# A depthwise conv of 31 taps: quarter-width column tiles on TensorE for some chunks, VectorE for the others

**Profiler page.** The page is one execution under the profiler, slowest core; times in us unless marked ns, Lnnn a source line. Parts: engine busy times, 40 slices in busy tenths (PEclk is TensorE's granted clock), DMA queues, the critical chain, the costliest instruction groups (busy, mean ns, idle before and its releaser), DMA issues.

```text
span 1236.8 us, 19429 instructions; the slowest of 8 cores (1226.3 to 1236.8 us)
## 1 busy us (share of the span) xinstructions
PE 1123.6 (91%) x6514; PEld 540.2 (44%) x6514; DVE 666.7 (54%) x1064; ACT 521.8 (42%) x984; POOL 464.5 (38%) x413
## 2 busy tenths in 40 slices
PE   1598998689999999888999999899999998979995
PEld 0354554334455555433444444444444444424442
DVE  0310214346687777544699687455997885430002
ACT  3134783243546413433546314435464134146500
POOL 5124636156213236636312337474122355420011
PEclk9998998799999999898999999899999999979998
DMA  9997687379889999784788787673798544423421
GB/s 178 199 174 124 109 163 128 80 192 197 158 156 158 179 194 183 228 193 148 172 183 174 173 187 224 221 224 107 168 264 216 173 150 175 150 89 136 152 86 68
DMA packets 40640, 205.13 MB, mean 166 GB/s; under 512 B 4016, under 2 KB 4400, under 8 KB 26544
## 3 DMA queue, kind: packets, MB, share of 16 engines
q0 software_dynamic: 20160, 76.62, 40.5%
q1 hardware_dynamic: 20384, 127.28, 30.3%
HBM read 237.58 MB, written 45.34 MB: 229 GB/s over the span
## 4 chain that ended last, share of the span: by engine, by line
PE 76%; DVE 5%; DMA 5%; POOL 5%; ACT 4%; issue 4%; POOLq 0%; DVEq 0%; SPq 0%; ACTq 0%
PE ps L680 18%; PE ps L701 18%; PE ps L448 6%; PE ps L588 6%; PE ps L657 4%; PE ps L538 4%; PE ps L566 4%; PE ps L533 4%; PE ps L636 3%; DMA ring<-wblk 2%; DMA xT<-xin 2%; PE ps L613 2%; POOL accN L1678 2%; ACT dgp L1363 2%; PE ps L519 1%
## 5 line engine op out<-in xcount | busy, mean ns | idle before, releaser
L1005 DVE SCALAR_TENSOR_TENSOR ps<-aext,cw_sb,ps 128x512 f32<-128x512 bf16 x552 | 368.8, 750 | 5.0 <-PE ps L448 4.8
L680 PE MATMUL ps<-s_t,ring 128*128 128x512 bf16 x1024 | 231.4, 382 | 3.3 <-ACT s_t L1340 1.9
L701 PE MATMUL ps<-r2f,ring 128*128 128x512 bf16 x1024 | 223.1, 379 | 0.0
L1678 POOL TENSOR_TENSOR accN<-accN,tq 128x512 f32<-128x512 f32 x84 | 107.2, 1277 | 265.4 <-ACT tq L1323 253.0
L680 PEld LDWEIGHTS ps<-s_t,ring 128*128 128x128 bf16 x1024 | 98.6, 98 | 122.2 <-issue 10.1
L1654 POOL DMA_DIRECT2D ring<-wblk x72 | 52.8, 735 | 263.4 <-PE ps L680 76.7
L701 PEld LDWEIGHTS ps<-r2f,ring 128*128 128x128 bf16 x1024 | 99.7, 98 | 119.2
L1323 ACT ACTIVATE tq<-xT 128x512 f32<-128x512 f32 x84 | 52.1, 627 | 221.3 <-DVE xT L1143 184.7
L588 PE MATMUL ps<-h,ring 128*128 128x512 bf16 x512 | 127.0, 406 | 12.9 <-DVE modT L909 3.7
L448 PE MATMUL ps<-aext,dgp 128*128 128x512 bf16 x440 | 111.9, 386 | 4.8 <-POOL dgp L1688 4.2
L1491 ACT ACTIVATE ps<-ps 128x512 f32<-128x512 f32 x128 | 74.7, 584 | 84.7 <-PE ps L680 84.7
(11 more groups left out here) (159 smaller groups left out, 1374.0 us busy)
## 6 DMA issues: line engine op xcount, KB each, us to landing
ring<-wblk POOLq DMA_DIRECT2D x72, 1024.0 KB, 13.9
ring<-wscr SPq DMA_DIRECT2D x68, 1024.0 KB, 6.2
wscr<-ring SPq DMA_DIRECT2D x32, 1024.0 KB, 10.8
xT<-xin SPq DMA_DIRECT2D x8, 1024.0 KB, 13.0
yo<-xT SPq DMA_DIRECT2D x12, 512.0 KB, 3.2
yo<-xT SPq DMA_DIRECT2D x8, 256.0 KB, 2.2
ncs_old<-sconv SPq DMA_DIRECT2D x1, 1664.0 KB, 18.3
xT<-shist POOLq DMA_DIRECT2D x4, 272.0 KB, 35.8
```

What stands on the lines that cost most here:

```text
L680: m = pe.matmul(psum[b][:, 0:NT], lhsT=wcol(slot, k, jj), rhs=s_t[:, k, :], start=k == 0, stop=k == 7)
L701: m = pe.matmul(psum[b][:, 0:NT], lhsT=slot[:, k * 128:(k + 1) * 128], rhs=r2f[:, k * 512:(k + 1) * 512], start=k == 0, stop=k == 31)
L1005: dve.scalar_tensor_tensor(out=ps[:, 0:NT], in0=aext[:, j, k:k + NT], scalar=cw[:, j, k:k + 1], in1=ps[:, 0:NT], op0=ALU.mult, op1=ALU.add ...
L1678: pool.tensor_tensor(out=accN[:, :], in0=accN[:, :], in1=tq[i % 2][:, :], op=ALU.add).then_inc(s["pool_acc"], 1)
```

**Starting point.**

| | before |
|---|---|
| median of 3 runs, us | 1244.5 (1242.56 to 1245.45) |
| profiled execution, us | 1238.35 (span of its slowest core 1236.8) |
| TensorE (PE) busy | 1123.6 us, 91% of the span |
| VectorE (DVE) busy | 666.7 us, 54% |
| ScalarE (ACT) busy | 521.8 us, 42% |
| GpSimd (POOL) busy | 464.5 us, 38% |
| chain that ended last | PE 76%, DVE 5%, DMA 5%, POOL 5%, ACT 4%, issue 4% |
| granted TensorE clock, 8 cores | 0.964 to 0.972 |

**Computes.**

```python
CONV_W = 31
h = (_rms(x) * (1.0 + sc1) + sh1).astype(dt)
z = h @ w_in
a_val, a_gate, u, ga, gb = jnp.split(z, ...)
a = a_val * jax.nn.sigmoid(a_gate)
a_ext = jnp.concatenate([conv_hist.astype(dt), a], axis=1)
conv = lax.conv_general_dilated(
    a_ext, conv_w[:, None, :].astype(dt), window_strides=(1,), padding='VALID',
    dimension_numbers=('NWC', 'WIO', 'NWC'), feature_group_count=D_CONV) + conv_b
cn = ((cf - mu) * lax.rsqrt(var + EPS) * ln_g + ln_b).astype(dt)   # layer norm over channels
o_a = jax.nn.silu(cn) @ w_conv_out
# pooling branch o_b from u; then
m = jax.nn.sigmoid(ga) * o_a + jax.nn.sigmoid(gb) * o_b
x = x + (g1 * (m @ w_out)).astype(dt)
h2 = (_rms(x) * (1.0 + sc2) + sh2).astype(dt)
x = x + (g2 * jnp.square(jax.nn.relu(h2 @ w_ff1)) @ w_ff2).astype(dt)
```

**Change tried.** In tile 0 all 8 chunks, and in tiles 1 to 3 the chunks 6 and 7, are now wholly on TensorE in another form. Sixteen transfers of ScalarE's queue copy the chunk's `aext` into a buffer `rep`: for each of four groups of 32 channels, four copies of its rows, each shifted by one token, stand on the 128 partitions. A 128x32 matrix then does four taps of 32 channels, so a chunk takes 8 rounds of 4 matmuls of 128x32, the four of a round writing the four quarters of the PSUM partitions. GpSimd builds the 32 matrices of a chunk in one operation. The chunks 0 to 5 of tiles 1 to 3 are wholly on VectorE, 31 taps each, in pairs. The sample's conv of tile 0 is done on VectorE by eight products and eight sums over the taps. ScalarE no longer builds diagonals. The conv of tile 0 moves from stages A, U and G to U and G alone, one chunk after every second group.

```diff
@@ constants and slot schedule
-T_PE = 8
...
+PE_CONV = [(0, j) for j in range(NCH)] + [(t, j) for t in range(1, NTILES) for j in (6, 7)]
+
+CONV_ORDER = [tuple(range(NCH))] + [(6, 7, 0, 1, 2, 3, 4, 5)] * (NTILES - 1)
+
+
+def cf_count(t, j):
+    return 8 * t + CONV_ORDER[t].index(j) + 1
...
     rates = [("A", 7, 3.46, 0.5), ("F1", 32, 1.73, 0.97), ("F2", 32, 1.73, 0.85), ("U", 8, 1.73, 0.95), ("G", 8, 1.73, 0.8)]
     slots = [(s, i, us * r) for s, n, us, r in rates for i in range(n)]
-    n_dve = CW - T_PE
-    taps, pairs, done, credit = {}, {("A", 0): 0}, 0, 0.0
+    total = 3 * 2 * CW
+    taps, done, credit = {}, 0, 0.0
     for s, i, got in slots:
-        if done >= 4 * 2 * n_dve:
-            taps[s, i] = 0
-            continue
         credit += got
         n = 0
-        while credit > 0 and done < 4 * 2 * n_dve:
...
+        while credit > 0 and done < total:
+            if s == "A" and i + 2 < 2 * (done // (2 * CW)) + 2:
+                credit = 0.0
+                break
             done += 1
             n += 1
             credit -= 0.75
         taps[s, i] = n
-    taps["end", 0] = 4 * 2 * n_dve - done
-    evict, total = {}, 0
+    taps["end", 0] = total - done
+    evict, so_far = {}, 0
     for s, i, got in slots:
-        total += taps[s, i]
+        so_far += taps[s, i]
         p = len(evict)
-        if p < 3 and total >= 2 * n_dve * (p + 1) + 4:
+        if p < 2 and so_far >= 2 * CW * (p + 1) + 4:
             evict[s, i] = p
-    return taps, pairs, evict
-TAPS, PAIRS, EVICT = conv_slots()
...
@@ buffers
+        tqn = sb("tqn", [128, 5 * NT])
+        tq = [tqn[:, i * NT:(i + 1) * NT] for i in range(2)]
+        tn = [tqn[:, i * NT:(i + 1) * NT] for i in range(2, 5)]
...
-        dgp = [sb(f"dgp{i}", [128, T_PE, 128], BF16) for i in range(2)]
+        wq = [sb(f"wq{i}", [128, 32, 32], BF16) for i in range(2)]
...
+        sct = xT[1][:, NCH * NS * AWS // 2:NCH * NS * AWS // 2 + 4 * NS * HC]
+        rep_t0 = [tqn[:].bitcast(BF16)[:, i * 4 * AR:(i + 1) * 4 * AR].rearrange("p (q x) -> p q x", x=AR) for i in range(2)]
+        rep_cf = [cf[:].rearrange("p c n -> p (c n)").bitcast(BF16)[:, i * 4 * AR:(i + 1) * 4 * AR].rearrange("p (q x) -> p q x", x=AR) for i in range(2)]
...
@@ tensor_program
-            def conv_pe(t, j):
-                b = 4 + (j % 3 if t == 0 else j % 4)
+            def conv_pe(u):
+                t, j = PE_CONV[u]
+                b = 4 + j % 4
+                if t == 0:
+                    if j >= 4:
+                        q.wait_ge("act_cf", cf_count(0, j - 4))
+                else:
+                    q.wait_ge("act_cf", cf_count(t - 1, j if t == 1 else j - 4))
                 bank_at["conv", t, j] = b
-                if b in bank_free:
...
+                q.wait_ge("pool_wq", u + 1)
+                q.wait_ge(f"rep{u % 2}", 256 * (u // 2 + 1))
+                a = (rep_t0 if t == 0 else rep_cf)[u % 2]
+                for g in range(8):
+                    for c in range(4):
+                        m = pe.matmul(psum[b][32 * c:32 * c + 32, 0:NT], lhsT=wq[u % 2][:, 4 * g + c, :], rhs=a[:, c, 4 * g:4 * g + NT], start=g == 0, stop=g == 7)
+                m.then_inc(s["pe_conv"], 1)
...
             def conv_slot(t, stage, i):
-                if t > 0 and (stage, i) in PAIRS:
...
+                if 0 < t < NTILES and stage == "F1" and i in (3, 5):
+                    conv_pe(PE_CONV.index((t, 6 + i // 5)))
...
             def hook_A0(j):
-                if j == 3:
-                    conv_pe(0, 0)
                 if j == 5:
                     mod_half(G1, 0)
-                    conv_pe(0, 1)
-                    conv_pe(0, 2)
                 if j == 7:
                     mod_half(G1, 1)
-                    conv_pe(0, 3)
             def hook_U0(j):
+                if j % 2 == 1:
+                    conv_pe(j // 2)
                 if j == 3:
                     mod_half(SC2, 0)
-                    conv_pe(0, 4)
                 if j == 7:
                     mod_half(SC2, 1)
-                    conv_pe(0, 5)
             def hook_G00(j):
-                if j == 0:
-                    conv_pe(0, 6)
+                if j % 2 == 1:
+                    conv_pe(4 + j // 2)
...
@@ vector_program
             def taps(t, count):
                 for _ in range(count):
-                    done = n["tap"] - 184 * (t - 1)
...
+                    done = n["tap"] - 6 * CW * (t - 1)
+                    p, r = divmod(done, 2 * CW)
+                    k, j = r // 2, 2 * p + r % 2
+                    b = 4 + j % 4
+                    if k == 0:
+                        q.wait_ge("act_cf", cf_count(t, j + 4 if p == 1 else j - 4) if p > 0 else cf_count(t - 1, j + 4))
+                        q.wait_ge("dve_a", 8 * t + j + 1)
+                        bank_at["conv", t, j] = b
+                        dve.tensor_scalar(out=psum[b][:, 0:NT], in0=aext[:, j, 0:NT], scalar1=cw[:, j, 0:1], scalar2=None,
+                                          op0=ALU.mult).then_inc(s["dve_tap"], 1)
                     else:
                         q.wait_ge("dve_tap", n["tap"] - 1)
-                    ps = psum[bank_at["conv", t, j]]
-                    dve.scalar_tensor_tensor(out=ps[:, 0:NT], in0=aext[:, j, k:k + NT], scalar=cw[:, j, k:k + 1], in1=ps[:, 0:NT],
-                                             op0=ALU.mult, op1=ALU.add).then_inc(s["dve_tap"], 1)
+                        dve.scalar_tensor_tensor(out=psum[b][:, 0:NT], in0=aext[:, j, k:k + NT], scalar=cw[:, j, k:k + 1], in1=psum[b][:, 0:NT],
+                                                 op0=ALU.mult, op1=ALU.add).then_inc(s["dve_tap"], 1)
                     n["tap"] += 1
+            def s_conv(u):
+                hf, tt = divmod(u, 4)
+                cc = slice(4 * hf, 4 * hf + 4)
+                o = sct.rearrange("p (c n k) -> p c n k", n=NS, k=HC)
+                q.wait_ge("in_cw", 16)
+                q.wait_ge("dve_saes", 2 * hf + 2)
+                step(dve.tensor_tensor(out=o, in0=aes[:, cc, :, tt:tt + HC], in1=cw[:, cc, 0:HC].unsqueeze(2).to_broadcast([128, 4, NS, HC]), op=ALU.mult))
+                step(dve.tensor_reduce(out=v4(cfs[:])[:, cc, :, tt], in_=o, op=ALU.add, axis=AX.X))
+            def s_conv_end():
+                q.wait_ge("in_vec", 16)
+                o = sct[:, 0:NCH * NW].rearrange("p (c n) -> p c n", n=NW)
+                step(dve.tensor_tensor(out=v4(o), in0=aes[:, :, :, HC:HC + LS], in1=cw[:, :, HC:CW].unsqueeze(3).to_broadcast([128, NCH, NS, LS]), op=ALU.mult))
+                step(dve.tensor_tensor(out=cfs[:], in0=cfs[:], in1=o, op=ALU.add))
+                dve.tensor_tensor(out=cfs[:], in0=cfs[:], in1=vecs[:, CONV_B, :].unsqueeze(2).to_broadcast([128, NCH, NW]),
+                                  op=ALU.add).then_inc(s["dve_scf"], 1)
...
             def hook_U0(j):
+                if j in (0, 1, 2, 4):
+                    s_conv((0, 1, 2, 4).index(j))
                 if j == 3:
                     mod_half(SC2, 0)
                 if j == 7:
                     mod_half(SC2, 1)
             def hook_G00(j):
+                if j % 2 == 1:
+                    s_conv(4 + j // 2)
...
@@ scalar_program
+            def conv_rep(u):
+                t, j = PE_CONV[u]
+                q.wait_ge("dve_const", 1)
+                q.wait_ge("dve_a", 8 * t + j + 1)
+                if u >= 2:
+                    q.wait_ge("pe_conv", u - 1)
+                if t == 0:
+                    q.wait_ge("pool_acc", 7)
+                else:
+                    q.wait_ge("dve_ltn", 8 * t)
+                a = (rep_t0 if t == 0 else rep_cf)[u % 2]
+                for r in range(4):
+                    for c in range(4):
+                        act.dma_start(out=a[32 * r:32 * r + 32, c, :], in_=aext[32 * c:32 * c + 32, j, r:r + AR]).then_inc(s[f"rep{u % 2}"], 16)
+            def conv_out(t, j):
+                e = cf_count(t, j) - 1
+                i = e - 8 * t
+                q.wait_ge("in_vec", 16)
+                if (t, j) in PE_CONV:
+                    q.wait_ge("pe_conv", PE_CONV.index((t, j)) + 1)
+                else:
+                    q.wait_ge("dve_tap", 6 * CW * (t - 1) + 2 * CW * (j // 2 + 1))
+                    q.wait_ge("pe_conv", 8 + 2 * t)
+                act.activation(out=cf[:, j, :], in_=psum[4 + j % 4][:, 0:NT], func=AF.Identity, bias=vecs[:, CONV_B, j:j + 1], scale=1.0).then_inc(s["act_cf"], 1)
+                q.wait_ge("act_cf", e + 1)
+                q.wait_ge("pool_cacc", 7 * t + (max(i - 2, 1) if i >= 2 else 0))
+                act.activation(out=tqc[i % 2][:, :], in_=cf[:, j, :], func=AF.Square).then_inc(s["act_csq"], 1)
+            def conv_slot(t, stage, i):
+                if not 0 < t < NTILES:
                     return
-                q.wait_ge("dve_const", 1)
...
+                if stage == "F1" and i in (0, 1):
+                    conv_rep(PE_CONV.index((t, 6 + i)))
```

(152 more changed lines are left out.)

86 lines of the change are left out of this document (17 added, 69 removed).

**Effect.** New time over old: 1.0565, so slower.

| | before | after |
|---|---|---|
| median, us (4 runs each) | 1244.97 | 1316.16 (1309.81 to 1317.95) |
| ratio, 95% interval | | 1.0565 [1.0528, 1.0603] |
| granted TensorE clock, 8 cores | 0.964 to 0.972 | 0.910 to 0.917 |

The change makes the kernel 5.65% slower, some 71 us. First, TensorE's waits over the whole span, before and then after (what waited, for what: us in total, times, longest us).

The account below looks back on a forecast made before the run. TensorE was taken to bound the kernel, DMA near behind. Of 79 us less TensorE work, 22 us from tile 0 and 3, 4 and 4 us from the others were counted, 33 us: 1212 us, 1184 to 1242 with 8 chances in 10.

Parts of the forecast that it names:

- TensorE's work per chunk falls from 8.7 us in tile 0 to 2.3 us: Conv chunks on TensorE: a round's four matmuls overlap at about a third of their serial time, 2.3 us a chunk.
- The rival that the column tiles run one after another: Column tiles run serially, 6.9 us a chunk; with waits for copies and ScalarE of 8 us, 1265 us; slower 0.14.
- ScalarE needs 6.2 us to issue a chunk's 16 transfers: In F1, issues at 0.39 us each hold up evictions and the matmuls behind them, some 4 us a tile.
- The copies take some 25 us of DMA time in tile 0: Up to the end of tile 0's F1, DMA has about 59 us free; eight chunks of copies take perhaps 25.
- Tile 0 gives 22 us: Tile 0's conv needs 52 us less TensorE work, of which 22 us were counted as gain.
- Later tiles keep 9 us of TensorE work each: Each later tile's conv drops to 4.6 us, 9 us less TensorE work; 3, 4 and 4 us counted as gain.
- Two taps more a tile: VectorE takes two more conv taps in each tile; no time was given for them.
- The sample's conv goes to VectorE where it is mostly idle: The sample's conv moves into stages where VectorE is busy 76.6 of 247 us; no cost was given.

**Why the prediction was wrong.**

The prediction was 1212 us, faster by 33 us; the kernel takes 1316 us. The main cause is the copies that feed the column tiles: with them left out (the matmuls then read the conv's input as it lies, so 14 chunks come out as other numbers), and all else of the change kept, the kernel takes 1220.2 us, 0.9885 [0.9848, 0.9923] of before, against 1.0565 with them. They cost 84 us. The prediction's sum priced them by ScalarE's issue time in F1, some 4 us a tile, and by 25 us of DMA time in tile 0, and had no term for TensorE standing still until a copy has landed, which was 88.5 us in all. That is the step that failed. Even without the copies the change gains 1.15%, 14 us, and not 33.

- *TensorE's work per chunk falls from 8.7 us in tile 0 to 2.3 us, as the four matmuls of a round overlap.* The overlap is right: a chunk's 32 matmuls of 128x32 took 1.91 us at a granted clock of 1.00, where 32 one after another at 0.216 us would take 6.9 us, so 3.6 times. But nine of the 14 chunks stood behind a wait, at about half the clock, and took 3.3 to 3.6 us, so a chunk took 3.0 us on average. The Trainium skill, "TensorE: Matmul & The Clock Gate", Part 3 (Packing small matmuls), gives 2.38 times for three column tiles and starts the tiles a few ns apart; the trace agrees with the second, as the four of a round start within 10 ns, and no run here has three tiles.
- *The rival that the column tiles run one after another, 1265 us.* They didn't. The side on which the time ended was named, the mechanism was not: waits for copies and ScalarE, at 8 us a chunk, were only an addition to it, and they are what happened, at 6.0 us for each of 14 chunks (84 us). Nor does 1265 us follow from its own terms: a gain of 1.8 us for each of tile 0's eight chunks and 8 us lost on each of 14 make some 1343 us.
- *ScalarE needs 6.2 us to issue a chunk's 16 transfers, 0.39 us each, which holds up the evictions in F1 and costs some 4 us a tile.* This step failed, first in size: 0.39 us was a transfer on SP's queue, and on ScalarE's an issue took 0.61 us, with 10.5 us for 16. Then in the path: in the three F1 TensorE waited 8.6, 14.5 and 20.7 us for copies and 3.6, 0 and 0 us for evictions. Its first use stood three groups, 5.3 us, into F1, earlier than the issue alone could end, and the second chunk's issue began only when the first's was over and one group was evicted. F1 grew by 13.0, 18.4 and 23.8 us against the same kernel without copies.
- *The copies take some 25 us of DMA time in tile 0, and weights hold back the rest of the gain.* For the copies this was the wrong quantity: bytes were priced, and what counts is time from issue to landing. With 16 transfers of 2 tokens instead of 540, almost no bytes, the kernel took 1312.9 us, a ratio of 1.0629, and the transfers landed after 6.5 us at the median, against 7.3 us of the full ones. Where TensorE stood for half of U in tile 0, DMA was busy 0.72 of the time. "DMA: Bandwidth & Descriptors" of the Trainium skill, section "Issuing engines are not separate DMA queues", says that transfers of all engines run on the same 16 DMA engines and interleave. The landings here fit that: a copy issued 0.6 us behind a 1 MB weight block landed some 9 us later, and eight issued behind two copies within HBM landed after 20 us and more. The same section calls the issue time usually small beside the transfer; of one transfer that is so here (0.61 us against 7.3 us to the landing), of sixteen in a row it is not (10.5 us). That weights hold back a part is so in stage A: without copies it fell from 76.5 to 59.3 us, with 15.7 us of waits for weight blocks, where it had 6.1.
- *Tile 0 gives 22 us.* It took 289.1 us instead of 256.9. There each chunk's copies wait for the chunk two before to be used, ScalarE issues for 10 to 13 us between its evictions, and TensorE waits 44.7 us for copies, after which it runs at half clock for a while. With 4 transfers a chunk of the same bytes tile 0 took 263.7 us, without copies 248.5 us. So even without them it gains 8 us, not 22: what stage A won, 17 us, the two G half lost again, 99.0 us against 90.0.
- *Later tiles keep 9 us of TensorE work each (the sum took 3 or 4 us of it, though 9 less 4 is 5).* Right for stages A and F: without copies they are 10 us shorter a tile. But U and the gates grew by 6.0, 5.9 and 7.3 us without copies, and by 5.7, 6.5 and 8.6 with them, which the prediction left out: VectorE's taps are now spread so that 17 of them fall into the first G, where 2 did, the last pair of chunks is evicted later, and TensorE waits 9.8 us instead of 3.2 us for the sums of the layer norm. "Two taps more a tile" hid that they also come later. No run put the taps earlier, so this share is read from the traces and not shown by an experiment.
- *The sample's conv goes to VectorE where it is mostly idle.* Its 16 operations of 2.15 us keep VectorE busy for 34 us in U and the first G. Without copies VectorE is busy for 62 of 99 us in both G, and TensorE waits 16.6 us for an operation of 0.23 us, where the same wait was 3.7 us before. In the 43 us ahead of this operation VectorE hardly pauses, and 17 of them are the sample's conv. So by the trace the term is not nothing, and it lies where tile 0 lost its 9 us; no run took it out, so its share is not shown.

Two kinds of delay make up the copies' 84 us, issue and landing. Issue: 4 transfers instead of 16 with the same bytes brought the ratio from 1.0565 to 1.0325. Landing: with two transfers before each of the first 16 groups of F1, and TensorE's use before groups 14 and 22, F1 took 71.5 and 59.5 us, where the kernel without copies has 69.2 and 59.1; with the use before groups 11 and 17 (and VectorE's pairs evicted six groups earlier) it took 82.9 and 76.3 us. With both mended in tiles 1 to 3, and 4 transfers a chunk in tile 0 too, the ratio was 1.0087. Left open: whether the later use would do without the spreading, as no run moved the use alone; why a small copy lands late behind a large one in some places and after under 2 us in others; and how much of tile 0's 40.6 us is the half clock that follows a wait (its eight chunks took 23.2 us, and would take 15.3 us at full clock; what the stages around them lost was not measured).

**What to carry to other kernels.**

A small transfer that feeds TensorE is priced by its issue on the engine that starts it and by the time to its landing beside the large transfers then in flight, not by its bytes; so count issues, and put a copy's last issue as far ahead of its use as the longest landing in that stretch of the trace. Sixteen issues in one go delay the last of them by the fifteen before it, and the engine's other work by all sixteen. A short operation that another engine waits for should not stand behind long ones in a program. And when a change moves work to an engine by a static schedule, compare where the last piece falls, not the sum.

**What the runs showed that was not expected.**

- A transfer's issue on ScalarE's queue took 0.60 to 0.62 us at the median whether it carried 32 rows of 2 tokens, of 540 tokens, or four times 540.
- 270 times fewer bytes left the landing nearly as it was (6.5 us against 7.3 us at the median).
- With 4 transfers a chunk, everything issued in the 12 us behind two copies of old state within HBM, whose result nothing in the kernel uses, landed only after 19.6 to 24.9 us. This was seen in the trace; no run moved the two copies.
- Spreading the issues alone was worth nothing (1.0589 against 1.0565), while spreading them with a later use was worth 2.0% of the time. The later use is what the two kernels differ in.
